# Attention transposes in front of the input projection's last half step

## The chip, the cores and the metric

One core of one Trainium2 chip runs the whole program. The metric is device time in microseconds (us) of one execution. TensorE (PE in the rows, PEld for its weight loads) does matmuls and transposes into eight PSUM banks; VectorE (DVE) and ScalarE (ACT) read the banks and write to the on-chip memory; GpSimd (POOL) does a few small powers; SyncE (SP) only issues transfers. The engines run their own instruction streams and meet at semaphores: an instruction that waits holds back everything behind it on its engine.

## The reference

The model is two layers over 256 tokens of width 1024, all in float32. The parts of a layer that matter here:

```
mod = silu(c) @ W_ada + b_ada          # shift1, scale1, gate1, shift2, scale2, gate2
u   = LN(x) * (1 + scale1) + shift1
z   = u @ W_in                         # one projection, columns of four head groups
A: latent attention (4 heads)   B: mLSTM (4 heads)
C: b * conv3(c * h)             D: differential attention (8 maps)
x   = LN(alpha * x + gate1 * concat(A, B, C, D) @ W_out)
u2  = LN(x) * (1 + scale2) + shift2
x   = LN(alpha * x + gate2 * MoE(u2))  # 16 experts, top 2
```

## The kernel before, in words

The kernel is written by hand: one function for each engine, each a straight list of instructions with waits. Nothing reorders them. Tokens stand in two tiles of 128.

**Input projection.** `W_in` is cut into 12 column tiles (n = 0 to 11). Each tile takes two half steps, `w_step(l, n, half)`, of 24 matmuls, since the product is made of three terms (high by high, high by low, low by high parts). Half step 2n + half writes bank 4 + (2n + half) % 4, and ACT moves it out (`z_done`, then `z_out`). The last three tiles feed the convolution of group C.

**Between projection and attention.** PE turns the rotated queries and keys of group D (`turn_diff`, 8 transposes, L1547), the gate rows of the mLSTM (`turn_rows`, 4, L1554), then the latent queries and keys of group A (`turn_qk`, 16, L1567), and spreads gate1 over the partitions (`gate_rows`, L1576). ACT and DVE move these out of the banks. DVE also computes the convolution (L1126 to L1142) and lambda (L1148 to L1153).

**Attention.** 16 maps go in 8 pairs p. PE makes the scores of pair p (L1595 to L1639), DVE takes row maxima (`measure`, L1224), ACT the exponentials (L776, L778), PE turns the probabilities of pair p - 1 (L1648), DVE copies them (`turned_out`, L1240), PE multiplies the values of pair p - 2 (L1674 to L1676). After pairs 3 and 5 DVE also scales outputs of group D (`diff_out`). Score banks alternate between 0, 1 and 2, 3; banks 4 and 5 take turned probabilities, 6 and 7 the values.

**Output projection and after.** `w_out_step(l, t, s)` multiplies token tile t by column tile s of `W_out`, which needs the loaded tile s at t = 0. DVE applies the gate and the norms to each token tile (`post_norm`, L963 and on), PE turns the result (L1476), makes columns of shift2 and scale2 (`columns_2`, L1463), and then comes the routing of the experts. In layer 0, DVE has eight steps (`ada_step`, L901) of the next layer's modulation in its list between the mLSTM output and `post_norm`; each needs a 512 KB load, in a ring of three buffers.

**Loads and slots.** SP issues all weight loads in one fixed list. A slot may be loaded again when the matmuls that last read it are done, which PE tells by the semaphore `w_free`. The increment isn't put on those matmuls but on a later one: after a tile's second half step the increment is "owed", and the next call of `then_free` pays it.

```
def then_free(mm):
    if owed:
        mm.then_inc(owed.pop(), 1)
```

`then_free` is called on the first matmul of every `w_step` and of every `w_out_step`, in `turn_latents`, `project_latents` and, on the second transpose of a tile, in `turn_diff`. `w_step` appends to `owed` at the end of its second half. SP's list after the projection is: four tiles of `W_out`, four chunks of expert weights (two loads each), two down tiles and, in layer 0, the eight modulation loads. The fourth `W_out` tile of layer 0 and the second of layer 1 wait for `w_free` to reach 12 in their layer, since the slots were read by tile n = 11; so do the expert loads. Each `W_out` tile is 1 MB.

Of the kernel before, what the change touches and what calls it, by code (L numbers as in the profile page):

```python
# [35 lines left out]
ALU = mybir.AluOpType  # L36
# [134 lines left out]
def build(nc, a, out):  # L171
    ctx = ExitStack()
    with ctx:
# [290 lines left out]
        def score_bank(at):  # L464
            return (0 if at // 2 % 2 else 2) + at % 2
# [147 lines left out]
        def _(act):  # L613
# [46 lines left out]
            for l in range(DEPTH):  # L660
# [64 lines left out]

                for n, (_, width, kind) in enumerate(W_IN_TILES):
# [25 lines left out]
                act.wait_ge(*Y(lam_dots, 1))  # L752
                nc.scalar.activation(lam[:, 2:4], lam[:, 0:2], ACT.Exp).then_inc(lam_exp, 1)

                act.wait_ge(*Y(rows_t, 1))
                nc.scalar.activation(nr_em[:, 1, :, :], bank[3][:, 8:16].rearrange("p (t h) -> p t h", t=NT), ACT.Exp,
                                     scale=-1.0)
                nc.scalar.activation(nr_em[:, 0, :, :], bank[3][:, 0:8].rearrange("p (t h) -> p t h", t=NT), ACT.Copy,
                                     scale=-1.0).then_inc(rows_out, 1)
                for t in range(NT):  # L760
                    act.wait_ge(*Y(qk_t, t + 1))
                    nc.scalar.activation(qfT[:, :, t * P:(t + 1) * P],
                                         bank[2 + t][0:QK, :].rearrange("p (h s) -> p h s", h=NH), ACT.Copy).then_inc(qT_out, 1)

                for half in range(2):
                    act.wait_ge(*Y(rows_g, half + 1))
                    nc.scalar.activation(gate_row[:, 0, half * 512:(half + 1) * 512], bank[4 + half][:, :],
                                         ACT.Copy).then_inc(rows_g_out, 1)
                for at, m in enumerate(MAP_AT):
                    act.wait_ge(*Y(s_done, at + 1))  # L770
# [113 lines left out]
        def _(dve):  # L884
# [120 lines left out]
            for l in range(DEPTH):  # L1005
# [118 lines left out]
                dve.wait_ge(*Y(z_out, 24))  # L1124
                dve.wait_ge(*Y(z_done, 24))
                V.memset(cuT[:, :, 0:2], 0.0)  # L1126
                link(V.tensor_tensor(cuT[:, :, 2:S + 2], ccT, chT, ALU.mult))
                y = conv_y
                dve.wait_ge(*Y(qk_ready, 1))
                for tap in (2, 1, 0):  # L1130
                    for c in range(2):
                        w = cur[:, C_SC + 3 * c + tap:C_SC + 3 * c + tap + 1]
                        src = cuT[:, c, tap:tap + S]
                        if tap == 2:
                            ins = V.tensor_scalar(y[:, c, :], src, w, None, ALU.mult)
                        else:
                            ins = V.scalar_tensor_tensor(out=y[:, c, :], in0=src, scalar=w, in1=y[:, c, :],
                                                         op0=ALU.mult, op1=ALU.add)
                        ins.then_inc(v, 1)
                        chain[0] += 1  # L1140
                    dve.wait_ge(v, chain[0])
                V.tensor_tensor(uT[:, 4:6, :], y, cbT[:], ALU.mult).then_inc(conv_ready, 1)  # L1142
                for t in range(NT):
                    dve.wait_ge(*Y(qk_t, 3 + t))
                    V.tensor_copy(kfT[:, :, t * P:(t + 1) * P],
                                  bank[t][0:QK, :].rearrange("p (h s) -> p h s", h=NH)).then_inc(kT_out, 1)
                dve.wait_ge(*Y(lam_exp, 1))
                link(V.tensor_tensor(lam[:, 4:5], lam[:, 3:4], lam[:, 2:3], ALU.subtract))  # L1148

                link(V.tensor_scalar(lam[:, 5:6], const[:, l + K_LI:l + K_LI + 1], -1.0, None, ALU.mult))  # L1150
                link(V.tensor_tensor(lam[:, 6:7], lam[:, 4:5], lam[:, 5:6], ALU.add))
                link(V.tensor_scalar(lam[:, 7:8], const[:, l + K_LI + DEPTH:l + K_LI + DEPTH + 1], 1.0, None, ALU.mult))
                link(V.tensor_scalar(cur[:, C_DFG:C_DFG + DV], cur[:, C_DFG:C_DFG + DV], lam[:, 7:8], None, ALU.mult))  # L1153


# [289 lines left out]
        def _(pe):  # L1445
# [112 lines left out]
            def turn_qk():  # L1558
# [3 lines left out]
                pe.wait_ge(*Y(d_out, 2))  # L1562
                for q, src in enumerate((qf, kf)):
                    for t in range(NT):
                        dst = bank[2 + t if q == 0 else t]
                        for h in range(NH):
                            mm = pe.transpose(dst[0:QK, h * P:(h + 1) * P], src[:, t, h * QK:(h + 1) * QK], ident)  # L1567
                        mm.then_inc(qk_t, 1)

            def gate_rows():  # L1570
# [3 lines left out]
                for half in range(2):  # L1574
                    c0 = 2 * D + half * 512
                    pe.matmul(bank[4 + half][:, :], ones, mod_acc[:, c0:c0 + 512], start=True,  # L1576
# [20 lines left out]
            def scores(p):  # L1597
# [3 lines left out]
                if p == 0:  # L1601
                    pe.wait_ge(*Y(qT_out, 2))
# [38 lines left out]
            def turn_probs(at):  # L1641
# [3 lines left out]
                else:  # L1645
                    pe.wait_ge(*Y(rows_g_out, 2))
# [180 lines left out]
            for l in range(DEPTH):  # L1827
# [113 lines left out]
```

## Time and profile before

| | us |
|---|---|
| median of 3 runs | 808.48 |
| lowest and highest run | 805.39, 816.08 |
| the profiled execution's own time | 817.07 |
| its span in the trace | 815.2 |
| PE busy, DVE busy | 698.0 (86%), 563.6 (69%) |
| mean granted clock of TensorE | 0.922 of full |

The trace is of one execution; times in it count from the start of the span. A row of the timeline gives start and length of a group of like instructions, and in brackets how long the engine had sat idle and what released it. Layer 0's projection ends at about 127 us, layer 1's at about 514 us; the output projections begin at 176.50 and 564.25 us.

### The profile page before, as it was taken

To read this page: it belongs to the slowest core of one execution; us is meant where nothing else is said; L and a number is where in the kernel's file an instruction comes from. 1 tells how busy PE (TensorE), PEld (TensorE's weight loads), DVE (VectorE), ACT (ScalarE), POOL (GpSimd) and SP (SyncE) were. 2 spreads that over 40 slices of the span, in tenths; PEclk is the share of its full clock that TensorE was granted. 3 is DMA by queue.
4 is the path that set the end of the run, shared out by engine and by line. 5 is a ranking of instruction groups with operands and counts; after the bars stand their busy time and mean duration, and the time that the engine had idled before them with its cause. 6 is when DMAs were issued, how large, how long until landed. Compare 5 with 4: busy or idle time off the path is not lost.

```text
span 815.2 us, 9410 instructions
## 1 busy us (share of the span) xinstructions
PE 698.0 (86%) x3550; PEld 559.9 (69%) x3550; DVE 563.6 (69%) x824; ACT 309.8 (38%) x469; POOL 35.8 (4%) x32
## 2 busy tenths in 40 slices
PE   1389898989858999999848999897985999999991
PEld 1389886778846666666447998676884766666650
DVE  6796986668876666766489996564577477665527
ACT  0154445313333444454305453431233344545510
POOL 3001000001100000000120000000110000000001
PEclk9999999999679999999966899999966899999996
DMA  9969968422307999998854990941030699998811
GB/s 350 379 226 321 322 237 307 185 103 79 104 0 256 353 400 377 389 371 303 296 189 137 330 373 6 320 196 52 1 104 0 211 329 391 370 374 307 286 52 54
DMA packets 81124, 192.36 MB, mean 236 GB/s; under 512 B 10408, under 2 KB 42408, under 8 KB 81068
## 3 DMA queue, kind: packets, MB, share of 16 engines
q1 hardware_dynamic: 75240, 184.73, 62.5%
q10 hardware_dynamic: 5832, 6.94, 2.6%
q8 instruction: 32, 0.52, 0.3%
q14 instruction: 20, 0.16, 0.1%
HBM read 190.60 MB, written 1.05 MB: 235 GB/s over the span
## 4 chain that ended last, share of the span: by engine, by line
PE 78%; DVE 12%; issue 4%; ACT 3%; DMA 2%; POOL 1%; POOLq 0%; SPq 0%; ACTq 0%; DVEq 0%
PE bank L1761 15%; PE bank L1787 13%; PE bank L1499 11%; PE bank L1766 7%; PE bank L1497 7%; PE bank L1702 7%; PE bank L1463 3%; PE bank L1821 2%; PE bank L1740 1%; DMA ada_open<-in_w_ada 1%; PE bank L1648 1%; DVE e_lo L1002 1%; DVE us_rest L1376 1%; PE bank L1777 1%; PE bank L1476 1%
## 5 line engine op out<-in xcount | busy, mean ns | idle before, releaser
L1002 DVE TENSOR_TENSOR e_lo<-e_ring,e_hi 128x2048 fp32r<-128x2048 f32 x64 | 146.5, 2290 | 76.4 <-ACT e_hi L644 76.4
L644 ACT ACTIVATE e_hi<-e_ring 128x2048 fp32r<-128x2048 f32 x64 | 122.1, 1908 | 42.1 <-PE bank L1702 42.1
L1787 PE MATMUL bank<-e_ring,hT 128*128 128x512 f32 x256 | 115.3, 593 | 2.3 <-ACT hT L831 2.3
L1761 PE MATMUL bank<-e_hi,us_hi 128*128 128x512 f32 x256 | 104.2, 407 | 5.6 <-DVE us_lo L1381 5.6
L1761 PE MATMUL bank<-e_hi,us_lo 128*128 128x512 f32 x256 | 101.1, 395 | 0.0
L901 DVE SCALAR_TENSOR_TENSOR mod_acc<-ada_ring,c_col,mod_acc 128x1024 f32<-128x1024 f32 x59 | 74.2, 1279 | 21.8 <-DMA ada_ring<-in_w_ada 21.8
L1787 PEld LDWEIGHTS bank<-e_ring,hT 128*128 128x128 f32 x256 | 48.1, 189 | 51.1 <-issue 49.1
L1499 PE MATMUL bank<-w_hi,u_hi 128*128 128x256 f32 (+2 forms) x224 | 68.6, 306 | 8.0 <-DVE u_lo L1021 7.2
L1766 PE MATMUL bank<-e_lo,us_hi 128*128 128x512 f32 x256 | 69.4, 393 | 0.0
L1499 PE MATMUL bank<-w_lo,u_hi 128*128 128x256 f32 (+2 forms) x224 | 67.9, 303 | 0.0
L1499 PE MATMUL bank<-w_hi,u_lo 128*128 128x256 f32 (+2 forms) x224 | 67.7, 302 | 0.0
L1761 PEld LDWEIGHTS bank<-e_hi,us_hi 128*128 128x128 f32 x256 | 48.9, 191 | 15.8 <-DVE us_lo L1381 6.2
L1702 PE MATMUL bank<-w_ring,uT 128*128 128x256 f32 x256 | 55.7, 380 | 1.7 <-issue 1.7
L1766 PEld LDWEIGHTS bank<-e_lo,us_hi 128*128 128x128 f32 x256 | 48.6, 190 | 10.4
L1761 PEld LDWEIGHTS bank<-e_hi,us_lo 128*128 128x128 f32 x256 | 48.9, 191 | 9.4
L1702 PEld LDWEIGHTS bank<-w_ring,uT 128*128 128x128 f32 x256 | 48.5, 190 | 8.6 <-issue 2.1
L632 ACT ACTIVATE w_hi<-w_ring 128x2048 fp32r<-128x2048 f32 (+2 forms) x24 | 43.9, 1833 | 26.9 <-DMA w_ring<-in_w_in 26.8
L1499 PEld LDWEIGHTS bank<-w_hi,u_hi 128*128 128x128 f32 x224 | 47.9, 214 | 8.7 <-issue 8.7
L826 ACT ACTIVATE silu<-bank 128x256 f32<-128x256 f32 x32 | 12.2, 383 | 107.1 <-PE bank L1766 107.1
L995 DVE TENSOR_TENSOR w_lo<-w_ring,w_hi 128x2048 fp32r<-128x2048 f32 (+2 forms) x24 | 52.1, 2177 | 0.4 <-ACT w_hi L632 0.3
L1463 PE MATMUL bank<-ident_mask,mod_acc 128*128 128x32 f32 x128 | 31.1, 416 | 22.0 <-DVEq L1013 17.4
L901 DVE SCALAR_TENSOR_TENSOR mod_acc<-ada_open,c_col,mod_acc 128x1024 f32<-128x1024 f32 x37 | 46.2, 1278 | 3.8 <-DMA ada_open<-in_w_ada 3.8
(259 smaller groups left out, 1201.2 us busy)
## 6 DMA issues: line engine op xcount, KB each, us to landing
e_ring<-in_w SPq DMA_DIRECT2D x128, 512.0 KB, 6.0
e_ring<-in_w SPq DMA_DIRECT2D x32, 1024.0 KB, 8.1
ada_ring<-in_w_ada SPq DMA_DIRECT2D x59, 512.0 KB, 7.8
w_ring<-in_w_in SPq DMA_DIRECT2D x20, 1024.0 KB, 6.1
ada_open<-in_w_ada SPq DMA_DIRECT2D x37, 512.0 KB, 7.6
w_ring<-in_w_out SPq DMA_DIRECT2D x8, 1024.0 KB, 5.7
w_ring<-in_w_in SPq DMA_DIRECT2D x2, 1056.0 KB, 6.0
ln_gb<-in_ln_g ACTq DMA_DIRECT2D x4, 512.0 KB, 3.8
```

The source lines that it names most:

```text
L632: nc.scalar.activation(w_hi[slot][:, :, 0:width], w_ring[w_slot(l, n)][:, :, 0:width], ACT.Copy).then_inc(hi_ready, 1)
L644: nc.scalar.activation(e_hi[slot][:], e_ring[E_RAW[c % len(E_RAW)]][:], ACT.Copy).then_inc(e_hi_ready, 1)
L901: V.scalar_tensor_tensor(out=part, in0=ada_open[buf][:], scalar=c_col[:, k:k + 1], in1=part, op0=ALU.mult, op1=ALU.add).then_inc(ada_free, 1)
L995: V.tensor_tensor(w_lo[w_slot(l, n)][cols], w_ring[w_slot(l, n)][cols], w_hi[w_high(l, n)][:].bitcast(F32)[cols], ALU.subtract).then_inc(l ...
L1002: V.tensor_tensor(e_lo[slot][:], e_ring[slot][:], e_hi[E_HIGH[c % len(E_HIGH)]][:].bitcast(F32), ALU.subtract).then_inc(e_lo_ready, 1)
L1463: mm = pe.matmul(bank[b][:, c0:c0 + MOD_W], cols, ones[:, 0:MOD_W], start=True, stop=True)
L1497: mm = pe.matmul(dst[:, 0:S], wt[:, k, half * P:(half + 1) * P], u[:, k, :], start=first, stop=final)
L1499: mm = pe.matmul(dst[:, 0:width], u[:, k, half * P:(half + 1) * P], wt[:, k, 0:width], start=first, stop=final)
L1702: mm = pe.matmul(bank[2 * t + s // 2][:, (s % 2) * 256:(s % 2 + 1) * 256], uT[:, k, t * P:(t + 1) * P], w[:, k, 0:256], start=(k == 0), st ...
L1761: pe.matmul(dst, u[:, h * KC // 2 + k, cols], hi[:, :, k, :], start=(h == 0 and k == 0 and q == 0), stop=False)
L1766: mm = pe.matmul(dst, us_hi[:, h * KC // 2 + k, cols], lo[:, :, k, :], start=False, stop=(h == 1 and k == KC // 2 - 1))
L1787: mm = pe.matmul(bank[banks[half]][:, :], hT[:, c * P:(c + 1) * P], w[:, c, half * 512:(half + 1) * 512], start=(start and c == 0), stop=( ...
```

## The change

`turn_diff` and `turn_qk` now stand between the two half steps of the last tile (n = 11), `turn_rows` after tile 10. `turn_qk` writes banks 4, 5 (queries) and 2, 3 (keys), and waits for `z_out` 22. ACT moves the turned data out before it moves out the last half step, and does the mLSTM rows and lambda's exponential after tile 10. The first pair's scores take banks 0, 1. `gate_rows` follows the scores of pair 1 and uses banks 6, 7. DVE copies the turned keys first; the convolution is cut into five pieces, one behind each of the pairs 0 to 4, and lambda stands behind pair 1.

```diff
 def score_bank(at):
-    return (0 if at // 2 % 2 else 2) + at % 2
+    return (2 if at // 2 % 2 else 0) + at % 2
 # ACT
                         src = bank[4 + step % 4]
+                        if step == 2 * NW_IN - 1:
+                            d_out_all()
+                            turned_queries_out()
                         act.wait_ge(*Y(z_done, step + 1))
...
-                    if n == 11:
-                        d_out_all()
+                    if n == 10:
+                        rows_and_lambda()
...
                 for at, m in enumerate(MAP_AT):
+                    if at == 2:
+                        for half in range(2):
+                            act.wait_ge(*Y(rows_g, half + 1))
+                            nc.scalar.activation(gate_row[:, 0, half * 512:(half + 1) * 512], bank[6 + half][:, :],
+                                                 ACT.Copy).then_inc(rows_g_out, 1)
 # DVE: between the pairs
+                    if p == 1:
+                        lambda_parts()
+                    if p <= 4:
+                        conv_step(p)
                     if p == 3:
                         diff_out(0)
 # PE
             def turn_qk():
...
-                pe.wait_ge(*Y(d_out, 2))
+                pe.wait_ge(*Y(z_out, 22))
...
             def scores(p):
                 if p == 0:
-                    pe.wait_ge(*Y(qT_out, 2))
+                    pe.wait_ge(*Y(d_out, 2))
...
             def turn_probs(at):
-                    pe.wait_ge(*Y(rows_g_out, 2))
+                    pe.wait_ge(*Y(qT_out, 2))
...
             def values(at):
                 pe.wait_ge(*Y(pt_out, at + 1))
+                if at == 0:
+                    pe.wait_ge(*Y(rows_g_out, 2))
...
                     for half in range(2):
                         if n == 1 and half == 1:
                             pe.wait_ge(*Y(mcol_ready, 1))
+                        if n == NW_IN - 1 and half == 1:
+                            turn_diff()
+                            turn_qk()
                         w_step(l, n, half)
...
-                    if n == 11:
-                        turn_diff()
+                    if n == 10:
                         turn_rows()
-                pe.wait_ge(*Y(z_out, 21))
-                turn_qk()
-                gate_rows()
                 for p in range(NPAIR + 2):
                     if p < NPAIR:
                         scores(p)
+                    if p == 1:
+                        gate_rows()
```

PE around the end of layer 0's projection, before: the last matmuls of half step 23 (w_hi, w_lo), the transposes, the gate rows (from mod_acc) and the first scores.

```order
L1497 MATMUL bank<-u_hi,w_lo_62 128x256
L1497 MATMUL bank<-u_lo,w_hi_78 128x256
L1547 MATMUL bank<-ident_mask,arena 128x128 [waits kv_out,d_roped]
L1547 MATMUL bank<-ident_mask,arena 128x128 x3
L1547 MATMUL bank<-ident_mask,arena 128x128 [waits q_out]
L1547 MATMUL bank<-ident_mask,arena 128x128 x3
L1554 MATMUL bank<-ident_mask,rows 128x4 [waits q_out]
L1554 MATMUL bank<-ident_mask,rows 128x4 x3
L1567 MATMUL bank<-ident_mask,arena 96x128 [waits rows_out,kv_out,d_out,qk_ready,z_out]
L1567 MATMUL bank<-ident_mask,arena 96x128 x15
L1576 MATMUL bank<-mod_acc,ident_mask 128x512 [waits z_out,acc_rest]
L1576 MATMUL bank<-mod_acc,ident_mask 128x512
```

The same place now: the last matmuls of half step 22, the transposes, and the first matmuls of half step 23.

```order
L1509 MATMUL bank<-u_hi,w_lo_62 128x256
L1509 MATMUL bank<-u_lo,w_hi_78 128x256
L1559 MATMUL bank<-ident_mask,arena 128x128 [waits kv_out,d_roped]
L1559 MATMUL bank<-ident_mask,arena 128x128 x3
L1559 MATMUL bank<-ident_mask,arena 128x128 [waits q_out]
L1559 MATMUL bank<-ident_mask,arena 128x128 x3
L1579 MATMUL bank<-ident_mask,arena 96x128 [waits rows_out,z_out,kv_out,qk_ready]
L1579 MATMUL bank<-ident_mask,arena 96x128 x15
L1509 MATMUL bank<-u_hi,w_hi_78 128x256 [waits z_out]
L1509 MATMUL bank<-u_hi,w_lo_62 128x256
```

The 24 transposes moved from behind half step 23 to the front of it; `turn_rows` (not shown) stands one tile earlier.

PE at the start of the output projection now (w_ring is a tile of W_out; the rows stand in the same order before): the last transposes of the attention output, then the eight steps.

```order
L1700 MATMUL bank<-ident_mask,arena 128x128 [waits y_ready]
L1700 MATMUL bank<-ident_mask,arena 128x128 x3
L1716 MATMUL bank<-w_ring_49,uT 128x256 [waits p_act,y_out_act,p_dve,conv_ready,slot_loaded0]
L1716 MATMUL bank<-w_ring_49,uT 128x256 x7
L1716 MATMUL bank<-w_ring_50,uT 128x256 [waits slot_loaded1]
L1716 MATMUL bank<-w_ring_50,uT 128x256 x7
L1716 MATMUL bank<-w_ring_51,uT 128x256 [waits slot_loaded2]
```

SP's list for layer 0 from the W_out tiles on (w_ring), the same rows before and now: expert chunks and down tiles (e_ring), then the modulation loads (ada_ring).

```order
L504 DMA w_ring_51<-in_w_out 128x8x256 [waits w_free]
L504 DMA w_ring_52<-in_w_out 128x8x256 [waits w_free]
L523 DMA e_ring_83<-in_w 128x1024 [waits w_free,ada_free]
L523 DMA e_ring_83<-in_w 128x1024
L523 DMA e_ring_84<-in_w 128x1024 x2
L523 DMA e_ring_85<-in_w 128x1024 x2
L523 DMA e_ring_86<-in_w 128x1024 x2
L531 DMA e_ring_87<-in_w 128x2x1024
L531 DMA e_ring_88<-in_w 128x2x1024
L482 DMA ada_ring<-in_w_ada 128x1024 [waits ada_free] x8
L523 DMA e_ring_82<-in_w 128x1024 [waits mix_done]
```

Nothing moved on SP or at the start of the output projection; what the waits there stand for is a matter of PE's list.

## Rows read from the trace of the kernel before

**Rows 1.** Page, part 4: the chain that ended last, by engine.
```profile
PE 78%; DVE 12%; issue 4%; ACT 3%; DMA 2%; POOL 1%; POOLq 0%; SPq 0%; ACTq 0%; DVEq 0%
```

**Rows 2.** Timeline (start, length, engine, line, tiles), layer 0, all engines.
```profile
127.30 1.04 PE L1547 MATMUL bank<-ident_mask,arena 128*128 128x128 f32 x8
...
128.27 0.41 PE L1554 MATMUL bank<-ident_mask,rows 4*128 4x4 f32 x4
...
130.92 1.92 PE L1567 MATMUL bank<-ident_mask,arena 128*96 128x128 f32 x16 [2.25 <-ACT nr_em L758]
...
132.68 1.88 PE L1576 MATMUL bank<-mod_acc,ident_mask 128*128 128x512 f32 x4
...
134.40 0.49 PE L1595 MATMUL bank<-im_bf 128*128 128x384 bf16 x2
```

**Rows 3.** Timeline of PE, the same place in layer 1.
```profile
513.65 1.04 PE L1547 MATMUL bank<-ident_mask,arena 128*128 128x128 f32 x8
...
522.43 0.49 PE L1595 MATMUL bank<-im_bf 128*128 128x384 bf16 x2
```

**Rows 4.** Windows (length, busy PE, PEld, DVE, ACT, POOL): convolution, lambda, two pairs.
```profile
127.90:131.90 4.00, 1.75 (x17) 1.52 (x16) 3.75 (x9) 3.03 (x7) 0.00 (x0) 1.00 0.79 268
133.60:134.70 1.10, 1.10 (x5) 0.33 (x3) 0.92 (x6) 0.69 (x2) 0.00 (x0) 1.00 0.95 272
138.72:145.37 6.65, 6.65 (x59) 5.33 (x56) 4.47 (x14) 4.01 (x18) 0.00 (x0) 1.00 1.02 409
```

**Rows 5.** Timeline of layer 0's attention: the first turned probabilities.
```profile
137.53 0.55 PE L1648 MATMUL bank<-ident_mask,arena 128*128 128x128 f32 x3 [0.50 <-ACT arena L778]
```

**Rows 6.** Waits of SP, 100 to 260 us: who for whom, total, times, longest.
```profile
SPq L504 <- PE bank L1547: 5.3, 1, 5.3
```

**Rows 7.** Timeline of SP, layer 0: the fourth W_out tile.
```profile
127.60 0.37 SPq L504 DMA_DIRECT2D w_ring<-in_w_out  x1
```

**Rows 8.** Timeline of SP, 100 to 260 us: the modulation loads.
```profile
133.54 52.61 SPq L482 DMA_DIRECT2D ada_ring<-in_w_ada  x8
```

**Rows 9.** Transfers of 133 to 134 us: issue, KB, us to landing.
```profile
ada_ring<-in_w_ada SPq DMA_DIRECT2D x1, 512.0 KB, 17.8
```

**Rows 10.** Timeline, layer 0, from the end of attention to the first norm.
```profile
174.86 3.67 DVE L901 SCALAR_TENSOR_TENSOR mod_acc<-ada_ring,c_col,mod_acc 128x1024 f32<-128x1024 f32 x3
...
175.70 0.34 ACTq L694 DMA_DIRECT2D ln_gb<-in_ln_g  x1
...
176.50 27.87 PE L1702 MATMUL bank<-w_ring,uT 128*128 128x256 f32 x128 [0.84 <-issue]
182.98 1.28 DVE L901 SCALAR_TENSOR_TENSOR mod_acc<-ada_ring,c_col,mod_acc 128x1024 f32<-128x1024 f32 x1 [4.45 <-DMA ada_ring<-in_w_ada]
...
188.63 1.28 DVE L901 SCALAR_TENSOR_TENSOR mod_acc<-ada_ring,c_col,mod_acc 128x1024 f32<-128x1024 f32 x1 [1.58 <-DMA ada_ring<-in_w_ada]
...
191.41 0.68 DVE L963 TENSOR_TENSOR tmp<-bank,gate_row 128x512 f32<-128x512 f32 x1
...
201.45 0.81 DVE L922 TENSOR_SCALAR tmp<-x_sb,mv,rstd 128x1024 f32<-128x1024 f32 x1 [0.67 <-POOL rstd L581]
```

**Rows 11.** Timeline of PE behind layer 0's output projection.
```profile
204.20 1.05 PE L1476 MATMUL bank<-ident_mask,tmp 128*128 128x128 f32 x8
205.09 7.71 PE L1463 MATMUL bank<-ident_mask,mod_acc 128*128 128x32 f32 x32
...
215.11 1.97 PE L1476 MATMUL bank<-ident_mask,tmp 128*128 128x128 f32 x8 [2.32 <-DVE tmp L922]
```

**Rows 12.** Timeline of PE near the start: the same kind of columns after a long wait.
```profile
32.32 7.83 PE L1463 MATMUL bank<-ident_mask,mod_acc 128*128 128x32 f32 x32 [17.39 <-DVEq L1013]
```

**Rows 13.** Windows as in rows 4; the last three figures: granted clock, transfer share, GB/s.
```profile
215.00:220.00 5.00, 4.89 (x24) 4.89 (x24) 2.94 (x6) 4.78 (x10) 0.00 (x0) 0.50 0.50 159
170.00:175.00 5.00, 4.26 (x25) 4.02 (x23) 4.05 (x12) 1.09 (x2) 0.00 (x0) 0.66 0.00 0
```

**Rows 14.** Layer 1: landing of its four W_out tiles, the last three issued together.
```profile
DMA to landing us min/median/max: 5.0/7.2/10.7
```

More of the change, by code:

```diff
@@ L724, in d_out_all, with rows_and_lambda, turned_queries_out @@
                                              bank[t][:, :].rearrange("p (b s) -> p b s", b=4), ACT.Copy).then_inc(d_out, 1)
+                def rows_and_lambda():
+                    act.wait_ge(*Y(lam_dots, 1))
+                    nc.scalar.activation(lam[:, 2:4], lam[:, 0:2], ACT.Exp).then_inc(lam_exp, 1)
+                    act.wait_ge(*Y(rows_t, 1))
+                    nc.scalar.activation(nr_em[:, 1, :, :], bank[3][:, 8:16].rearrange("p (t h) -> p t h", t=NT), ACT.Exp,
+                                         scale=-1.0)
+                    nc.scalar.activation(nr_em[:, 0, :, :], bank[3][:, 0:8].rearrange("p (t h) -> p t h", t=NT), ACT.Copy,
+                                         scale=-1.0).then_inc(rows_out, 1)
+                def turned_queries_out():
+                    for t in range(NT):
+                        act.wait_ge(*Y(qk_t, t + 1))
+                        nc.scalar.activation(qfT[:, :, t * P:(t + 1) * P],
+                                             bank[4 + t][0:QK, :].rearrange("p (h s) -> p h s", h=NH), ACT.Copy).then_inc(qT_out, 1)
                 for n, (_, width, kind) in enumerate(W_IN_TILES):
@@ L750, in _ @@
                     act.dma_start(mod_acc[0:1, 0:2 * D], a["b_ada"][l + 1:l + 2, 0:2 * D]).then_inc(acc_bias, 16)
[L752 to L768, printed above, removed]
-                for at, m in enumerate(MAP_AT):
+                for at, m in enumerate(MAP_AT):
+                    if at == 2:
[3 more added lines that the diff above has]
+                                                 ACT.Copy).then_inc(rows_g_out, 1)
                     act.wait_ge(*Y(s_done, at + 1))
@@ L1122, in _ @@
                 dve.drain().then_inc(acc_rest, 1)
[L1124 to L1142, printed above, removed]
                 for t in range(NT):
@@ L1145, in _ @@
                     V.tensor_copy(kfT[:, :, t * P:(t + 1) * P],
[L1146 to L1151, printed above, removed]
@@ L1152, in _, with lambda_parts @@
-                link(V.tensor_scalar(lam[:, 7:8], const[:, l + K_LI + DEPTH:l + K_LI + DEPTH + 1], 1.0, None, ALU.mult))
-                link(V.tensor_scalar(cur[:, C_DFG:C_DFG + DV], cur[:, C_DFG:C_DFG + DV], lam[:, 7:8], None, ALU.mult))
+                                  bank[2 + t][0:QK, :].rearrange("p (h s) -> p h s", h=NH)).then_inc(kT_out, 1)
+                def lambda_parts():
+                    dve.wait_ge(*Y(lam_exp, 1))
+                    link(V.tensor_tensor(lam[:, 4:5], lam[:, 3:4], lam[:, 2:3], ALU.subtract))
+                    link(V.tensor_scalar(lam[:, 5:6], const[:, l + K_LI:l + K_LI + 1], -1.0, None, ALU.mult))
+                    link(V.tensor_tensor(lam[:, 6:7], lam[:, 4:5], lam[:, 5:6], ALU.add))
+                    link(V.tensor_scalar(lam[:, 7:8], const[:, l + K_LI + DEPTH:l + K_LI + DEPTH + 1], 1.0, None, ALU.mult))
+                    link(V.tensor_scalar(cur[:, C_DFG:C_DFG + DV], cur[:, C_DFG:C_DFG + DV], lam[:, 7:8], None, ALU.mult))
@@ new lines, in conv_step @@
+                def conv_step(step):
+                    if step == 0:
+                        dve.wait_ge(*Y(z_out, 24))
+                        dve.wait_ge(*Y(z_done, 24))
+                        V.memset(cuT[:, :, 0:2], 0.0)
+                        link(V.tensor_tensor(cuT[:, :, 2:S + 2], ccT, chT, ALU.mult))
+                    elif step <= 3:
+                        tap = 3 - step
+                        if step == 1:
+                            dve.wait_ge(*Y(qk_ready, 1))
+                        for c in range(2):
+                            w = cur[:, C_SC + 3 * c + tap:C_SC + 3 * c + tap + 1]
+                            src = cuT[:, c, tap:tap + S]
+                            if step == 1:
+                                ins = V.tensor_scalar(conv_y[:, c, :], src, w, None, ALU.mult)
+                            else:
+                                ins = V.scalar_tensor_tensor(out=conv_y[:, c, :], in0=src, scalar=w, in1=conv_y[:, c, :],
+                                                             op0=ALU.mult, op1=ALU.add)
+                        link(ins)
+                    else:
+                        V.tensor_tensor(uT[:, 4:6, :], conv_y, cbT[:], ALU.mult).then_inc(conv_ready, 1)
@@ L1561, in turn_qk @@
                 pe.wait_ge(*Y(rows_out, 1))
-                pe.wait_ge(*Y(d_out, 2))
+                pe.wait_ge(*Y(z_out, 22))
                 for q, src in enumerate((qf, kf)):
                     for t in range(NT):
-                        dst = bank[2 + t if q == 0 else t]
+                        dst = bank[4 + t if q == 0 else 2 + t]
                         for h in range(NH):
@@ L1575, in gate_rows @@
                     c0 = 2 * D + half * 512
-                    pe.matmul(bank[4 + half][:, :], ones, mod_acc[:, c0:c0 + 512], start=True,
+                    pe.matmul(bank[6 + half][:, :], ones, mod_acc[:, c0:c0 + 512], start=True,
                               stop=True).then_inc(rows_g, 1)
```

## The prediction

> **What bounds the kernel.** I read the page first: the chain that ended last is 78% PE [rows 1], so time is won or lost where PE stands still. Then the timeline between projection and attention in both layers [rows 2, 3], the windows of DVE [rows 4], the waits and issues of SP [rows 6 to 8], and the stretch behind the output projection [rows 10, 11]. Two things should be seen. First, PE has a real gap where the change works: 7.10 us from the end of layer 0's last half step to the first scores (127.30 to 134.40) and 8.78 us in layer 1 (513.65 to 522.43), with 2.25 us of plain waiting for ACT's mLSTM rows in it. Second, SP's fourth `W_out` load waited 5.3 us for a transpose of `turn_diff`, L1547 [rows 6]: that transpose pays the last `w_free`, and 0.30 us after it began SP issued [rows 7].
>
> **The part that the change is about.** In front of half step 23 go 1.04 (`turn_diff`) and 1.92 us (`turn_qk`), and 0.41 us of `turn_rows` one tile earlier [rows 2]. The inputs are there: ACT does the rows while PE is in half step 22, and DVE's last rotation ended before half step 22 did. So the distance from the last half step to the scores becomes 3.4 us, moved in front, and some 0.2 us behind. That gains 7.10 - 3.6 = 3.5 us in layer 0 and 8.78 - 3.6 = 5.2 in layer 1.
>
> Some of it goes back inside the attention. DVE gets 3.75 us of convolution and 0.92 of lambda between the pairs [rows 4]; in two pairs it was busy 4.47 of 6.65 us, so 1.09 are free in each, 4.4 in four pairs. In sum that nearly fits, but not piece by piece: the two taps behind pair 3 (about 0.9 us) stand in front of `diff_out`, on which the next maxima already wait. On PE, 1.88 us of `gate_rows` now precede the first turned probabilities, where only 0.50 us was idle [rows 2, 5]: 1.38 us. I take 0.9 + 1.4 = 2.3 us a layer back; the ends are 0 (all covered) and 4.67 + 1.38 = 6.1. Net: -1.2 in layer 0, -2.9 in layer 1, together **-4.1 us**, ends -8.7 and +3.4. ACT's two gate evictions lie beside the PE work just counted, and the new bank numbers cost nothing, as the old readers are done by then.
>
> **What the change moves without naming it.** `w_free` is paid by the next `then_free` after a tile's second half step. Before, that was `turn_diff`. Now `turn_diff` runs when nothing is owed (half step 22 has just paid for tile 10), and from half step 23 on no function calls `then_free` until `w_out_step`. So the twelfth release comes on the first `W_out` matmul, about 49 us later in layer 0 (127.30 to 176.50) and likewise in layer 1. Everything on SP behind it waits that long: in layer 0 one `W_out` tile, four expert chunks, two down tiles and the modulation loads; in layer 1 three `W_out` tiles, then the expert loads. Call the start of the output projection T.
>
> Layer 0. Its fourth `W_out` tile is first needed at T + 10.5 us (three of eight steps of 27.87 / 8 = 3.48) [rows 10] and a tile landed in at most 10.7 us, the others in less [rows 14]: covered. The expert chunks are first read after five steps, T + 17.4, when 17 us at 409 GB/s [rows 4] have brought 7 MB: covered. The modulation loads are not covered: DVE has eight of its steps in line before `post_norm`. Before, the first three were loaded long ago (started 174.86), and the last ended by 191.41, T + 14.9. Now the first lands 151.3 - 127.6 = 23.7 us after SP starts (issue 133.54, landing 17.8 [rows 7 to 9]), SP starts at T + 0.4, and the two norm loads issued on ACT at 175.70, 1.05 MB, share the transfers: 1.05 MB at 409 GB/s is 2.6 us, of which about 1.1 passes before; I add 1.5 (ends 0 and 2.6). First step: T + 25.6, its end T + 26.9. The other five loads need buffers freed by DVE: a step came 6.84 us after the first buffer's release (176.14 to 182.98) beside the norm loads, and 4.37 after the next release (184.26 to 188.63) without them. Two such rounds without neighbours, 2 x (4.37 + 1.28), and a last step behind them make 12.9; the row of before makes 15.3 for the same. I take 12.9: the norms are loaded by then. So DVE comes to `post_norm` at T + 39.8 in place of T + 14.9, 24.9 us later. Of these 1.9 were free: the normed tile was ready at 202.26 and PE took it at 204.20 [rows 10, 11]. PE, done at T + 27.9, now waits some 23 us for it: **+23.0 us**, ends 21.5 (no sharing) and 26.5 (all of it, 15.3).
>
> PE's clock falls in such a wait. The eight transposes took 1.05 us right after full work and 1.97 at a granted clock of 0.50, the lower of the two levels [rows 11, 13]: +0.9. The 32 column matmuls behind them took 7.71 us in the first case and 7.83 after 17.39 us of waiting [rows 11, 12]: +0.1. The Trainium skill (TensorE: Matmul & The Clock Gate, What's actually happening) says an idle array is throttled to 1.2 GHz, half its rate; taken at its word it would double the columns as well, 7.7 us more, for a total change of +32.2. Those rows speak against that for these small matmuls, so the sum keeps **+0.9**.
>
> Layer 1. Here the *second* `W_out` tile waits for the release. Needed at T + 3.48, it is issued at T + 0.4 in front of two more, and lands in 5.0 us if like the fastest, 7.2 if like the middle of the four [rows 14]; 6.0, with 0.9 of the 1.5 for the norm loads, gives T + 7.3, a stall of **3.8 us** (ends 1.9 and 6.6). The next tiles land by the time they are due. The Trainium skill (DMA: Bandwidth & Descriptors, Queues, rings and completion order) has a transfer engine take turns between queue rows; no row here has two queues begin together, so how evenly they share stays open. PE's clock: after a shorter wait layer 0 shows 0.66 in 5 us [rows 13], 1.7 us of lost work; I take half, +0.9 (ends 0 and 1.7). The expert loads, 10 to 20 us later than before against the projection, are needed only at T + 17 and after; this layer has no modulation loads.
>
> **Sum.** -4.1 + 23.0 + 0.9 + 3.8 + 0.9 = **+24.5 us**. The profiled execution would go from its own 817.07 to 841.6; the runs' median, 808.48, lies 8.6 lower, and on it I predict **833 us**. The Trainium skill (DMA: Bandwidth & Descriptors, Rules for kernel authors) advises issuing a transfer early and waiting late; this change does the reverse, without a line in it that names a load.
>
> **Rivals.** (1) *The loads stay early*: should the twelfth release be paid before the attention by something I overlooked, only the first part is left, -4.1, or 804 us (800 to 812), not slower. For it speaks the size of the PE gap; against it that none of `turn_qk`, `gate_rows`, `scores`, `turn_probs`, `values`, `turn_y` calls `then_free`. The point at which it decides is whether SP issues the fourth tile before or after T. 6%. (2) *The late loads cost less*: SP and transfers, free of everything else, bring the modulation faster than the 23.7 us read during attention, and layer 1's tile is nearly in time. The transfers were at full share (1.02) and 409 GB/s in the two pairs [rows 4], so little is to be had: the 8.9 MB up to the third modulation load (17 loads of 512 KB) take 21.8 us at that rate, 2 less. With the full gain of the attention that is 815 to 824 us. 7%. (3) *The attention gains nothing* and DVE's pieces cost 6 us a layer, while PE stays at half clock longer after its wait: +3.4 for -4.1, and some 4 more, 845 to 855. 9%. That the change doesn't close the gap at all (`turn_qk` waits for ACT's rows in front of half step 23) is within (3). My forecast has 78%.
>
> **Range and chances.** The forecast's terms give 823 to 847 at their ends; rivals add tails on both sides, of which I leave out 2 in 10: 820 to 847. A change is told from none at about 2%, 16 us: below 792 faster, above 825 slower. Slower 0.87, within 0.11, faster 0.02.
>
> **What would show it.** In the changed profile: SP's fourth `W_out` load of layer 0 released by the output projection's matmul; transfers near zero during both attentions and full during both output projections; DVE waiting about 25 us for modulation loads in front of `post_norm`; PE idle 20 us and more before the eight transposes behind layer 0's output projection, a wait of about 4 us for the second tile in layer 1's; scores 0.2 to 0.5 us after the last half step. Wrong if SP's loads run in the attention, or if PE's wait behind the output projection is under 10 us.

## The result and the profile after

| | before | changed |
|---|---|---|
| median, us (4 runs each on the same chip) | 809.18 | 837.49 |
| lowest and highest | 805.39, 816.08 | 836.25, 841.49 |
| the profiled execution's own time, us | 817.07 | 841.49 |
| its span, us | 815.2 | 839.7 |
| mean granted clock of TensorE | 0.922 | 0.913 |

The ratio of the runs is 1.0334, with an interval of 1.0296 to 1.0371: slower by 24 to 30 us. The forecast was 833 us (820 to 847), slower.

The chain of waits is read first, on the page of the changed kernel (shares of the span by engine):

```profile
PE 70%; DVE 15%; DMA 6%; issue 5%; ACT 2%; POOL 1%; SPq 1%; POOLq 0%; ACTq 0%; DVEq 0%
```

PE held 78% before [rows 1]. What it lost went to DVE (from 12% to 15%) and to DMA (from 2% to 6%). So transfers now take more of the path. Whose, is told by the waits of SP from 100 to 300 us (who for whom, total, times, longest):

```profile
SPq L504 <- PE bank L1716: 53.9, 1, 53.9
```

L504 is the load of a `W_out` tile, L1716 the first matmul of the output projection. Before, the same load waited 5.3 us for a transpose of `turn_diff` [rows 6]. The timeline of SP and then that of PE around it (start, length, engine, line, operation, tiles, count, and in brackets the idle time before and what ended it):

```profile
173.37 0.37 SPq L504 DMA_DIRECT2D w_ring<-in_w_out  x1
173.85 4.81 SPq L523 DMA_DIRECT2D e_ring<-in_w  x8
178.72 1.72 SPq L531 DMA_DIRECT2D e_ring<-in_w  x2
180.49 27.13 SPq L482 DMA_DIRECT2D ada_ring<-in_w_ada  x8
```

```profile
121.60 1.03 PE L1559 MATMUL bank<-ident_mask,arena 128*128 128x128 f32 x8
122.47 1.91 PE L1579 MATMUL bank<-ident_mask,arena 128*96 128x128 f32 x16
127.07 0.50 PE L1607 MATMUL bank<-im_bf 128*128 128x384 bf16 x2
...
142.36 0.46 PE L1688 MATMUL bank<-arena 128*128 128x128 f32 x2 [1.36 <-DVE ln_gb L1189]
...
172.67 27.86 PE L1716 MATMUL bank<-w_ring,uT 128*128 128x256 f32 x128 [0.84 <-issue]
224.81 1.97 PE L1488 MATMUL bank<-ident_mask,tmp 128*128 128x128 f32 x8 [24.28 <-DVE tmp L928]
226.58 7.66 PE L1475 MATMUL bank<-ident_mask,mod_acc 128*128 128x32 f32 x32
236.55 1.97 PE L1488 MATMUL bank<-ident_mask,tmp 128*128 128x128 f32 x8 [2.32 <-DVE tmp L928]
```

The fourth tile leaves 0.70 us after the first matmul of the output projection (172.67) where it left at 127.60 [rows 7], and everything in SP's list stands behind it: the eight modulation loads come after ten expert loads. PE did get what the change was made for: `turn_diff` and `turn_qk` (L1559, L1579) run one behind the other before the last half step, and the first scores (L1607) follow at 127.07 instead of 134.40 [rows 2]. But behind the output projection it stands still for 24.28 us, for DVE. DVE's timeline says why:

```profile
198.73 3.72 DVE L907 SCALAR_TENSOR_TENSOR mod_acc<-ada_ring,c_col,mod_acc 128x1024 f32<-128x1024 f32 x3 [27.62 <-DMA ada_ring<-in_w_ada]
203.68 1.28 DVE L907 SCALAR_TENSOR_TENSOR mod_acc<-ada_ring,c_col,mod_acc 128x1024 f32<-128x1024 f32 x1 [1.23 <-DMA ada_ring<-in_w_ada]
205.98 2.55 DVE L907 SCALAR_TENSOR_TENSOR mod_acc<-ada_ring,c_col,mod_acc 128x1024 f32<-128x1024 f32 x2 [1.02 <-DMA ada_ring<-in_w_ada]
209.55 1.28 DVE L907 SCALAR_TENSOR_TENSOR mod_acc<-ada_ring,c_col,mod_acc 128x1024 f32<-128x1024 f32 x1 [1.02 <-DMA ada_ring<-in_w_ada]
212.70 1.29 DVE L907 SCALAR_TENSOR_TENSOR mod_acc<-ada_ring,c_col,mod_acc 128x1024 f32<-128x1024 f32 x1 [1.87 <-DMA ada_ring<-in_w_ada]
213.90 0.68 DVE L969 TENSOR_TENSOR tmp<-bank,gate_row 128x512 f32<-128x512 f32 x1
```

The first modulation step, at 174.86 before [rows 10], waits 27.62 us for its load; `post_norm` (L969) starts at 213.90 instead of 191.41. In layer 1 the second `W_out` tile is late, in PE's timeline:

```profile
582.32 3.69 PE L1716 MATMUL bank<-w_ring,uT 128*128 128x256 f32 x16 [0.84 <-issue]
590.50 26.13 PE L1716 MATMUL bank<-w_ring,uT 128*128 128x256 f32 x112 [4.49 <-DMA w_ring<-in_w_out]
616.46 1.04 PE L1488 MATMUL bank<-ident_mask,tmp 128*128 128x128 f32 x8
```

Cut at PE's own events, the two traces differ like this ("T" is the first `W_out` matmul; the distance ends at the first norm transposes, L1488, before L1476):

| stretch, us | before | changed | difference |
|---|---|---|---|
| start to end of layer 0's half step 22 | 124.45 | 121.60 | -2.9 |
| from there to T | 52.05 | 51.07 | -1.0 |
| T to the norm's transposes | 27.70 | 52.14 | +24.4 |
| from these to the next token tile's | 10.91 | 11.74 | +0.8 |
| to the end of layer 1's half step 22 | 295.69 | 296.28 | +0.6 |
| from there to T | 53.45 | 49.49 | -4.0 |
| T to the norm's transposes | 27.70 | 34.14 | +6.4 |

The fifth row is mostly `turn_rows`, 0.41 us of PE that now stand ahead of half step 22 in either layer, and the first row has the same 0.41. The rest of the first row, -3.3 us, is not the change: nothing else differs in that stretch. In the trace of before two windows of it are at a lower clock, in that of the changed kernel they are not. The windows of before (length; busy PE, PEld, DVE, ACT, POOL; then granted clock, share and GB/s of the transfers), and of the changed kernel:

```profile
55.00:60.00 5.00, 5.00 (x35) 5.00 (x35) 5.00 (x4) 1.12 (x4) 0.00 (x0) 0.73 1.02 370
60.00:65.00 5.00, 5.00 (x28) 5.00 (x28) 4.93 (x15) 2.04 (x2) 2.80 (x2) 0.59 0.87 279
```

```profile
55.00:60.00 5.00, 5.00 (x45) 5.00 (x45) 5.00 (x4) 2.34 (x3) 0.00 (x0) 1.00 1.05 385
60.00:65.00 5.00, 5.00 (x44) 5.00 (x44) 4.93 (x15) 2.07 (x3) 2.81 (x2) 1.00 1.06 393
```

PE was busy all the time in both and did 63 matmuls against 89 in those 10 us. Such stretches come and go between executions; they limit what one pair of traces can say to some 3 us.

### The profile page after: what moved, and what is told of

Its sections match the earlier page's. It is cut to its first block, busy times and chain, and to the rows that moved or that the text cites. A ratio compares the mean times of both kernels' runs of the same rounds, so it can differ in the third digit from the quotient of the medians.

```text
span 839.7 us, 9418 instructions
## 1 busy us (share of the span) xinstructions
PE 695.2 (83%) x3550; PEld 556.3 (66%) x3550; DVE 562.9 (67%) x824; ACT 309.6 (37%) x469; POOL 35.8 (4%) x32
## 3 DMA queue, kind: packets, MB, share of 16 engines
HBM read 190.60 MB, written 1.05 MB: 228 GB/s over the span
## 4 chain that ended last, share of the span: by engine, by line
PE 70%; DVE 15%; DMA 6%; issue 5%; ACT 2%; POOL 1%; SPq 1%; POOLq 0%; ACTq 0%; DVEq 0%
PE bank L1775 14%; PE bank L1801 12%; PE bank L1511 10%; PE bank L1780 7%; PE bank L1509 7%; DMA ada_ring<-in_w_ada 3%; PE bank L1716 3%; PE bank L1475 3%; PE bank L1835 1%; DVE mod_acc L907 1%; PE bank L1754 1%; DMA ada_open<-in_w_ada 1%; DVE e_lo L1008 1%; PE bank L1488 1%; DVE arena L1248 1%
## 5 line engine op out<-in xcount | busy, mean ns | idle before, releaser
L1511 PE MATMUL bank<-w_hi,u_hi 128*128 128x256 f32 (+2 forms) x224 | 66.6, 297 | 8.8 <-DVE u_lo L1027 7.2
L1511 PE MATMUL bank<-w_lo,u_hi 128*128 128x256 f32 (+2 forms) x224 | 66.0, 295 | 0.0
L1511 PE MATMUL bank<-w_hi,u_lo 128*128 128x256 f32 (+2 forms) x224 | 65.7, 293 | 0.0
L1716 PE MATMUL bank<-w_ring,uT 128*128 128x256 f32 x256 | 57.7, 388 | 6.2 <-DMA w_ring<-in_w_out 4.5
L1716 PEld LDWEIGHTS bank<-w_ring,uT 128*128 128x128 f32 x256 | 49.6, 195 | 14.0 <-DMA w_ring<-in_w_out 4.9
L1488 PE MATMUL bank<-ident_mask,tmp 128*128 128x128 f32 x64 | 14.5, 405 | 48.3 <-DVE tmp L928 48.3
L1511 PEld LDWEIGHTS bank<-w_hi,u_hi 128*128 128x128 f32 x224 | 45.8, 204 | 9.5 <-issue 9.5
```

What stands on the lines that cost most here:

```text
L1511: mm = pe.matmul(dst[:, 0:width], u[:, k, half * P:(half + 1) * P], wt[:, k, 0:width], start=first, stop=final)
L1716: mm = pe.matmul(bank[2 * t + s // 2][:, (s % 2) * 256:(s % 2 + 1) * 256], uT[:, k, t * P:(t + 1) * P], w[:, k, 0:256], start=(k == 0), st ...
```

## The experiments

The theory: the twelfth `w_free` of a layer comes at T instead of before the attention, and that alone makes the kernel slower; the moved transposes are a gain. The rival: the attention itself got worse, or the lost release costs little. Ratios are to the kernel before on the same chip, whose median there was 809 to 811 us. A kernel made from the changed one has its line numbers shifted by two or three behind an edit.

**1. The release given back.** The first causal matmul of each attention pays what is owed; all else as in the changed kernel.

```diff
 def causal(dst):
-    pe.matmul(dst[:, 0:384], ident_bf, mask3_bf, ...)
+    return pe.matmul(dst[:, 0:384], ident_bf, mask3_bf, ...)
 ...  # scores(p)
-    causal(dst[i])
+    mm = causal(dst[i])
+    if p == 0 and i == 0:
+        then_free(mm)
```

> The changed kernel, with the twelfth slot release of each layer paid on the first matmul of the first pair's scores. Theory (late loads): both costs of the late release go (25.2 us in layer 0 and 6.4 in layer 1 by the two traces), the gain between projection and output projection stays (1.0 and 3.8), so about 5 us below the kernel before: 804 us, 800 to 808; SP issues the fourth W_out tile during the first scores and DVE waits under 8 us in all for modulation loads. Rival (the moved transposes and the pieces of the convolution cost the time themselves): it stays near 837.

Measured: 805.68 us, ratio 0.9941 (0.9906 to 0.9976). The waits of SP and DVE, and PE's timeline:

```profile
SPq L504 <- PE bank L1607: 8.0, 1, 8.0
```

```profile
DVE mod_acc L907 <- DMA ada_ring<-in_w_ada: 6.9, 4, 4.4
```

```profile
173.55 27.86 PE L1718 MATMUL bank<-w_ring,uT 128*128 128x256 f32 x128 [0.84 <-issue]
201.25 1.05 PE L1488 MATMUL bank<-ident_mask,tmp 128*128 128x128 f32 x8
```

One increment on another matmul takes the whole loss away: T to the transposes is 27.70 us again, as it was before. What is left of the change is a gain of 2 to 8 us. The rival, a worse attention, falls.

**2. The other half: the old order with the release taken out of `turn_diff`.**

```diff
 # turn_diff, in the kernel before
-    if b == 1:
-        then_free(mm)
```

> The kernel before, with nothing moved but the release: turn_diff no longer pays it, so it falls on the first matmul of the output projection. Theory: all of the loss without any of the gain, 809 + 25 + 6 = 840 us, 836 to 845. Rival (moved work costs the time): no change, 809.

Measured: 844.5 us, ratio 1.041 (1.0356 to 1.0464). No transpose has moved here, and the waits of SP and of PE are like those of the changed kernel (53.9 us, and 24.28 for the longest of PE):

```profile
SPq L504 <- PE bank L1700: 54.6, 1, 54.6
```

```profile
PE bank L1476 <- DVE tmp L922: 25.5, 2, 23.2
```

So the late release is sufficient by itself, and the moved transposes are not needed for the loss. -0.6% of the first run and +4.1% of this one make +3.5%, and the change measured +3.3%.

**3 and 4. The release given back in one layer only** (the edit of run 1 with one more condition; `l == 0` in run 3, `l == 1` in run 4).

```diff
-    if p == 0 and i == 0:
+    if p == 0 and i == 0 and l == 0:
         then_free(mm)
```

> The changed kernel with the early release in layer 0 alone. Theory: layer 0's 25 us go, layer 1's stall of 4.5 us and its 1.9 us at low clock stay: 804 + 6 = 810 us, 807 to 814. Second rival (the loss is the same kind in both layers, late W_out tiles): about half of the 33 us goes, 820 us.

> The changed kernel with the early release in layer 1 alone. Theory: layer 1's 6.4 us go and layer 0's 25 stay: 837 - 6 = 830 us, 827 to 834. Second rival (same kind in both layers): 820 us.

Measured: given back in layer 0, 814.4 us, ratio 1.0037 (1.0007 to 1.0066), 0.4 us above the 807 to 814 that were expected; in layer 1, 830.31 us, 1.0263 (1.0195 to 1.0331), as expected. Against run 1 the late release thus costs 1.0% (8 us) in layer 1 and 3.2% (26 us) in layer 0, together 4.2%, and 3.9% were there to be explained (1.0334 less 0.9941). PE's timeline of layer 1 in the kernel that is late there alone:

```profile
554.17 5.38 PE L1718 MATMUL bank<-w_ring,uT 128*128 128x256 f32 x16 [0.84 <-issue]
562.31 25.95 PE L1718 MATMUL bank<-w_ring,uT 128*128 128x256 f32 x112 [2.76 <-DMA w_ring<-in_w_out]
```

The wait is shorter than the changed kernel's 4.49 us, but only because the first tile's matmuls took 5.38 us in place of 3.69. The second tile is there at the same time in both: T + 8.14 and T + 8.18. A wait's length alone would have misled; the moment of the landing is the thing to compare.

**5. The last two pieces of the convolution later** (run 1, with steps 3 and 4 behind pair 6 instead of pairs 3 and 4), so that they no longer stand in front of `diff_out`.

```diff
-    if p <= 4:
+    if p <= 2:
         conv_step(p)
+    if p == 6:
+        conv_step(3)
+        conv_step(4)
```

> The changed kernel with the early release, and the convolution's last three pieces behind pair 6 in place of pairs 3 and 4. In the changed kernel's trace PE waited 1.36 us in pair 4 for DVE's scaling of group D, which stood behind the third piece. Theory (pieces that don't fit cost the chain): that wait goes in both layers, from the end of half step 22 to the output projection 49.7 us in layer 0 and 48.1 in layer 1 (51.07 and 49.49 in the changed kernel), 2.8 us in all: 803 us with before at 810. Rival (DVE's idle time covers the pieces anywhere): same as with the early release alone, within 1 us.

Measured: 804.86 us, ratio 0.995 (0.992 to 0.998), where run 1 had 0.9941. PE's wait behind `diff_out`, in run 1 and here:

```profile
PE bank L1690 <- DVE ln_gb L1189: 1.4, 1, 1.4
```

```profile
PE bank L1693 <- DVE ln_gb L1189: 0.4, 1, 0.4
```

The wait that the prediction had named is real and shrinks by 1.0 us, and no gain can be seen in the time. Two layers would make 2 us, within the intervals: inconclusive. From half step 22 to T the traces show 47.10 and 48.91 us in the two layers, against 48.25 and 49.47 in run 1, but the mean granted clock of these stretches differs too: 1.00 and 0.93, against 0.96 and 0.97.

**6. The gate rows in front of the first scores** (run 1, with `gate_rows` moved).

```diff
 for p in range(NPAIR + 2):
+    if p == 0:
+        gate_rows()
     if p < NPAIR:
         scores(p)
-    if p == 1:
-        gate_rows()
```

> The changed kernel with the early release, gate_rows back in front of the first scores (banks 6 and 7). It then waits for the last half step's move out of its bank, 0.6 to 0.7 us, and its 1.9 us stand on PE with nothing beside them. Theory: 1.2 us slower a layer (52.3 and 50.7 us from half step 22 to the output projection), 2.4 in all, 808 us. Rival (the place of gate_rows is covered by DVE's chain): no change.

Measured: 810.13 us, ratio 1.0001 (0.9971 to 1.0032). It is slower than run 1 by 0.6%, which speaks for the place behind the second pair. How much stays open: 4.5 us by the medians of these runs, 2.4 expected, and the intervals allow 1 to 9. In PE's timeline the gate rows wait 0.56 us and then stand in front of the first scores:

```profile
130.81 1.96 PE L1588 MATMUL bank<-mod_acc,ident_mask 128*128 128x512 f32 x4 [0.56 <-ACT arena L754]
132.60 0.49 PE L1607 MATMUL bank<-im_bf 128*128 128x384 bf16 x2
```

From `turn_diff` to the first scores it is 132.60 - 124.62 = 7.98 us, and 5.47 in run 1 (130.77 - 125.30): 2.5 us more in layer 0, and as much in layer 1. How much of it reaches T the traces don't settle. Layer 1 takes 49.70 us from half step 22 to T, only 0.2 more than run 1's 49.47, at the same mean granted clock of 0.97: the attention gave the rest back, as the rival has it. Layer 0 takes 52.32 against 48.25, but its mean clock was lower, 0.93 against 0.96.

**7. The whole convolution behind pair 0** (run 1 with this edit; one run).

```diff
-    if p <= 4:
-        conv_step(p)
+    if p == 0:
+        for step in range(5):
+            conv_step(step)
```

> The changed kernel with the early release, the convolution in one piece behind pair 0. Theory (pieces): 3.75 us of DVE in front of the third map's maxima; about 2 us slower a layer than in five pieces, less the 1.4 that the late piece costs there: 51.7 and 50.1 us from half step 22 to the output projection. Rival (cutting it does nothing): 51.1 and 49.5.

Measured: 811.56 us, one execution, which tells little against run 1's 802.54 to 811.27. From half step 22 to T it took 49.6 and 51.6 us in the two layers against 48.3 and 49.5 in run 1, 3.5 us more. That would say the pieces are worth having; a single trace doesn't show it, least of all in layer 1, where the mean granted clock of the stretch was 0.90 against 0.97.

**8. The changed kernel with its late release, three modulation loads ahead of the expert loads.** If queue order is what makes the release dear, moving loads should cheapen it.

```diff
+    for i in range(ADA_SLOTS):              # 3
+        load_ada(ADA_AT["next"] + i)
     for c in range(len(E_RAW) - 1):
         load_up(l, c)
     for e in range(2):
         load_down(l, e)
-    for i in range(ADA_EARLY):              # 8
+    for i in range(ADA_SLOTS, ADA_EARLY):
         load_ada(ADA_AT["next"] + i)
```

> The changed kernel with its late release, but SP issues the first three modulation loads ahead of the expert loads in layer 0. Theory (layer 0's price is the queue in front of the modulation loads): DVE's first step comes at T + 8 in place of T + 26, the other five loads stay behind the expert loads and end at about T + 35 in place of T + 41.3: 6 us less, 831 us. Rival (the price is the late start of all transfers, whatever the order): no change, 837.

Measured: 836.77 us, ratio 1.0327 (1.0274 to 1.038): a miss, nothing gained. DVE's timeline (T was 173.84) and the landing of the five loads left behind:

```profile
185.00 3.67 DVE L910 SCALAR_TENSOR_TENSOR mod_acc<-ada_ring,c_col,mod_acc 128x1024 f32<-128x1024 f32 x3 [12.72 <-DMA ada_ring<-in_w_ada]
203.91 3.80 DVE L910 SCALAR_TENSOR_TENSOR mod_acc<-ada_ring,c_col,mod_acc 128x1024 f32<-128x1024 f32 x3 [15.24 <-DMA ada_ring<-in_w_ada]
```

```profile
ada_ring<-in_w_ada SPq DMA_DIRECT2D x5, 512.0 KB, 15.6
```

The three steps did run early, at T + 11.2 instead of T + 26.1. But the fourth load needs a free buffer, so that it was issued behind the first step, at 187.72, and by then ten expert loads stood in front of it, 6 MB. It landed about 16 us later, and DVE's last step ended at 212.96, T + 39.1, against T + 41.3 in the changed kernel. What counts is the last load of the row, not the first. The expectation had put the last step's end at T + 35, 4 us too early.

**9. All eight ahead.** The loop of run 8 with all of them in front:

```diff
+    for i in range(ADA_EARLY):              # 8
+        load_ada(ADA_AT["next"] + i)
     for c in range(len(E_RAW) - 1):
 ...
-    for i in range(ADA_EARLY):
-        load_ada(ADA_AT["next"] + i)
```

> The changed kernel with its late release, but in layer 0 SP issues all eight modulation loads ahead of the expert loads, where the run before (three ahead, five behind) left T to turn_x at 50.0 us: there the first three steps ran at T + 11.2 and the next five loads landed 15.6 to 15.9 us after issue, behind 6 MB of expert loads. Theory (the order in SP's queue decides what the last modulation load waits for): first three steps again at T + 11, the next three loads land some 5 us after their buffers are freed, the last two 5 us later, so DVE's last step ends at about T + 26 and PE's wait before turn_x falls from 22.1 us to between 0 and 6. Layer 1 keeps its 6 us. Total 837.5 - 20 = 817 us (812 to 823). Rival (the order inside the queue matters little, the shared transfers take the same time whatever comes first): as before, 835 to 838. Expert loads come some 14 us later and ACT's split of them waits; if that holds up PE, up to 10 us of the gain are lost.

Measured: 825.61 us, ratio 1.016 (1.011 to 1.0211). The five loads now land in a median of 4.3 us, DVE's steps end at 197.53, T + 23.5, and PE waits 4.8 us instead of 24.3. The landing of those five, DVE's timeline and PE's:

```profile
ada_ring<-in_w_ada SPq DMA_DIRECT2D x5, 512.0 KB, 4.3
```

```profile
193.41 4.12 DVE L907 SCALAR_TENSOR_TENSOR mod_acc<-ada_ring,c_col,mod_acc 128x1024 f32<-128x1024 f32 x3 [1.37 <-DMA ada_ring<-in_w_ada]
197.45 0.68 DVE L969 TENSOR_TENSOR tmp<-bank,gate_row 128x512 f32<-128x512 f32 x1
```

```profile
174.03 29.55 PE L1716 MATMUL bank<-w_ring,uT 128*128 128x256 f32 x128 [0.84 <-issue]
208.37 1.67 PE L1488 MATMUL bank<-ident_mask,tmp 128*128 128x128 f32 x8 [4.79 <-DVE tmp L928]
```

The mechanism is as expected, and the order within SP's queue is shown to carry a large part of layer 0's loss: T to the norm's transposes falls from 52.14 to 34.34 us, 17.8 of the 24.4 that the change had added, and by the ratios 1.7% of the time comes back of layer 0's 3.2%. The time missed its range by 3 us: 15.2 us of span came back against the changed kernel, not 20. Of the 19.5 us less of waiting, 1.7 are lost since the output projection ran at a lower clock in this execution (29.55 for 27.86 us, granted 0.66 in its first 5 us), another 1.4 before T, and 1.5 behind layer 1's norm transposes, where it stays open why.

## Why the prediction was right, point by point

**The mechanism** was right, and runs 1 and 2 show it from both sides: the release moved by 46 us (SP's issue from 127.60 to 173.37) because the function that had paid it now runs when nothing is owed.

**Layer 0's wait** was priced at +23.0 and measured +24.4. The parts: first modulation step at T + 25.6 predicted, T + 26.1 in the trace; the last one's end at T + 39.8 predicted and T + 41.3 in the trace. The five steps behind the first three took 10.31 us from 203.68 to 213.99, with a wait of 1.0 to 1.9 us before each group, so they too were short of loads. Of the two prices for them, 12.9 and 15.3 us from the end of the first step, the trace gives 213.99 - (198.73 + 1.28) = 14.0. (The 12.9 is 12.6 by the terms that the prediction writes down; the other 0.3 us is the pause of before in front of the last step [rows 10], which it doesn't name.)

**The clock behind that wait** was priced at +0.9 and measured +0.8. The windows of the changed kernel, one in the output projection, one in the wait, one behind it:

```profile
185.00:190.00 5.00, 5.00 (x24) 4.39 (x24) 0.00 (x0) 0.00 (x0) 0.00 (x0) 1.00 1.03 410
...
215.00:220.00 5.00, 0.00 (x0) 0.00 (x0) 4.54 (x8) 0.00 (x0) 1.40 (x1) 0.50 0.01 3
...
226.00:235.00 9.00, 8.24 (x36) 8.10 (x34) 7.94 (x16) 0.39 (x2) 2.07 (x2) 0.50 0.00 0
```

At a granted clock of 0.50, the lower of the two levels, the eight transposes took 1.97 us in place of 1.05, and the 32 column matmuls 7.66 in place of 7.71 [rows 11]. So the price held, but rows 12 alone couldn't carry it: in the trace of before that stretch is recorded at a granted clock of 1.00, and only other runs record the level there, as run 2, with 0.50 from 30 to 40 us and the same 7.83 us. And the 7.7 us that the Trainium skill's rule (TensorE: Matmul & The Clock Gate, What's actually happening: an idle array is throttled to half its rate) would have added if taken for these matmuls too did not come. The level is as that section says; that everything on PE takes twice as long at it doesn't follow, as these columns show.

**Layer 1** was under-priced: 3.8 + 0.9 predicted, 6.4 measured. The second tile landed at T + 8.2, not T + 7.3 as worked out from an estimate between the fastest and the middle landing [rows 14], which makes 4.5 us of waiting. And the 112 matmuls behind it took 26.13 us where 112/128 of 27.86 would be 24.38: 1.75 us for the clock, at the upper end (1.7) of the bound and twice the value chosen. The window of the changed kernel in which they begin:

```profile
590.00:595.00 5.00, 4.50 (x13) 3.69 (x14) 0.00 (x0) 0.00 (x0) 0.00 (x0) 0.66 1.11 361
```

The granted clock is 0.66 here, and 1.00 in each 5 us from 595 to 615. Run 3 puts the term at 8 us by medians, with an interval of about 4 to either side.

**The attention** was priced at -1.2 and -2.9. With `turn_rows` counted in, the two traces show -0.6 and -3.6, but here the scatter of the clock is as large as the term: the changed kernel's layer 0 had a stretch at 0.55 and 0.77 from 150 to 160 us, in the mLSTM pairs, and before had its own. From half step 22 to T the mean granted clock was 0.93 and 0.94 in the two layers before, 0.93 and 0.97 in the changed kernel, and 0.96 and 0.97 in run 1. Run 1 shows -3.4 and -3.6 by its trace, part of which is this higher clock, and -4.8 us in all by its ratio (-2.0 to -7.6). From the end of half step 22 to the scores it was 9.95 and is 5.47 us in layer 0 of both the changed kernel and run 1: with the 0.41 of `turn_rows` against it 4.1 us are gained where 3.5 were forecast. The 8.78 us that the prediction took as layer 1's gap [rows 3] hold some 1.7 us of low clock: `turn_qk` and `gate_rows` took 2.84 and 2.69 us there, against 1.92 and 1.88 in layer 0 [rows 2], and the clock was granted 0.50 from 519 to 521 us. Layer 0 had the same 2.25 us of waiting without it, so this part could not be counted on. Of the part given back, the wait in front of the values behind `diff_out` is there (1.36 us); the rest can't be told apart.

**The sum** of +24.5 us for the profiled execution against 24.4 (841.49 - 817.07) is luckier than it looks: without the 3.3 us that the traces differ by where nothing was changed, it is 27.7. By medians it is 24 to 30, so the forecast of 833 lies 4.5 us under 837.49: layer 1's term was too small by 1.7 and layer 0's by 1.4; the attention's gain can't be told from its price, and what is left stays open.

**The rivals.** That the loads stay early (804 us) was priced right for a case that did not happen: run 1 makes it happen, at 805.68. That late loads would cost less is out: the transfers ran at 410 GB/s (the first row of the windows above), the rate that it was priced with, and the wait was still 24 us. That the attention gains nothing is out by run 1.

The Trainium skill (DMA: Bandwidth & Descriptors, Rules for kernel authors) advises to issue early and wait late; run 1 against the changed kernel shows what that was worth here, 3.9%.

## What to carry to other kernels

When a step is moved, look at what signals ride on its instructions, not only at what it computes: here a buffer's release sat on a transpose, and moving it ahead of the reads it reports let the duty fall to the next caller, 46 us later. Run 1, the change with the release put on the attention's first matmul, is better than both kernels, by 0.6% (0.2 to 0.9) against before. Runs 8 and 9 show that a late release costs by the *last* load that the next stage needs from the queue behind it, so loads whose consumer stands in line before the next stage belong ahead of those that are only needed later.

## What was not expected of the hardware

The clock falls in different places in executions of the same code. The stretch from 55 to 65 us, with PE busy without a gap, was granted 0.73 and 0.59 in the trace of before and 0.76 and 0.56 in that of run 1, and 1.00 twice in those of the changed kernel, of run 2 and of run 9. Their work there is the same, and run 4, whose loads are late in layer 0 like those three, shows the stretch too (0.74 and 0.57). It costs some 3 us. No run here shows what decides it.

A recorded clock of 1.00 early in the span isn't proof of the full clock. In the trace of before it is 1.00 from the start to 55 us, yet the projection's first matmuls, at 45 us, start 0.21 us apart, and the same matmuls 0.12 apart from 50.6 us on. Run 2 records 0.50 from 20 to 45 us, 0.67 from 45 to 50 and 1.00 behind that.

The output projection, 128 matmuls in a row, took 27.86 us in most traces and 29.55 in four (runs 4, 5 and 9 in layer 0, run 7 in layer 1), with 0.66 granted in its first 5 us: 1.69 us, the same step as the 5.38 against 3.69 us for its first 16 matmuls in run 3.
